# Sparse attention by chunks of 64 queries, two heads in a tile

**Profile.** One profiled execution on the slowest core, in us unless ns is written; L12 is line 12 of the kernel. 1 busy time (PEld: TensorE's weight loads), 2 busy tenths in 40 slices (PEclk: granted clock), 3 DMA queues, 4 the chain that ended last, 5 costly groups with the idle time before them and its releaser, 6 DMA issues. The chain is left out here.

```text
span 811.0 us, 12886 instructions; the slowest of 8 cores (798.6 to 811.0 us)
## 1 busy us (share of the span) xinstructions
PE 715.5 (88%) x4843; PEld 642.3 (79%) x4843; DVE 496.3 (61%) x916; ACT 392.9 (48%) x668; POOL 272.3 (34%) x327
## 2 busy tenths in 40 slices
PE   4969999897867767988999999998889999999994
PEld 4869998776756544755677888997889999999994
DVE  3433543258787899759899986432364666666332
ACT  5654435264463445655554446565254444444442
POOL 0133456243275223300200002920025655656650
PEclk9979999699988789999999989999799999999998
DMA  8667535824631720023000032000708666646741
GB/s 253 216 202 231 179 113 158 242 69 133 171 133 47 170 63 1 1 52 53 20 1 1 1 122 88 1 1 4 205 28 229 178 166 180 182 133 192 187 117 54
DMA packets 113526, 92.76 MB, mean 114 GB/s; under 512 B 18188, under 2 KB 102996, under 8 KB 112728
## 3 DMA queue, kind: packets, MB, share of 16 engines
q1 hardware_dynamic: 113464, 91.93, 40.4%
HBM read 81.82 MB, written 8.00 MB: 111 GB/s over the span
## 5 line engine op out<-in xcount | busy, mean ns | idle before, releaser
L1913 POOL TENSOR_TENSOR fw_w_lo<-fh_stage,fw_w_hi 128x1024 fp32r<-128x1024 f32 (+1 forms) x38 | 111.4, 2932 | 108.6 <-ACT fw_w_hi L1906 108.6
L52 PE MATMUL ff_bank<-fh_h_hi,fw_w_hi 128*128 128x260 f32 x352 | 99.3, 282 | 0.9 <-PEq L77 0.8
L54 PE MATMUL ff_bank<-fh_h_hi,fw_w_lo 128*128 128x260 f32 x352 | 99.4, 282 | 0.0
L53 PE MATMUL ff_bank<-fh_h_lo,fw_w_hi 128*128 128x260 f32 x352 | 99.2, 282 | 0.0
L52 PE MATMUL pj_zp<-pj_wk_hi,pj_xt_hi 128*128 128x304 f32 x256 | 84.5, 330 | 12.0 <-DVE pj_wk_lo L1249 10.4
L1645 ACT ACTIVATE pre_probt<-at_p_t 128x512 f32<-128x512 f32 x96 | 52.3, 596 | 74.2 <-PE at_p_t L1532 74.0
L53 PE MATMUL pj_zp<-pj_wk_lo,pj_xt_hi 128*128 128x304 f32 x256 | 81.8, 320 | 0.0
L54 PE MATMUL pj_zp<-pj_wk_hi,pj_xt_lo 128*128 128x304 f32 x256 | 81.3, 317 | 0.0
L1906 ACT ACTIVATE fw_w_hi<-fh_stage 128x2048 fp32r<-128x2048 f32 (+1 forms) x38 | 64.2, 1689 | 28.0 <-PE ff_bank L54 20.8
L1913 DVE TENSOR_TENSOR fw_w_lo<-fh_stage,fw_w_hi 128x1024 fp32r<-128x1024 f32 (+1 forms) x38 | 45.3, 1193 | 49.2 <-ACT fw_w_hi L1906 49.2
L815 POOL TENSOR_TENSOR pj_xt_lo<-pj_xt,pj_xt_hi 128x1024 fp32r<-128x1024 f32 x15 | 35.8, 2384 | 110.3 <-ACT pj_xt_hi L845 110.2
(11 more groups left out here) (345 smaller groups left out, 1844.5 us busy)
## 6 DMA issues: line engine op xcount, KB each, us to landing
fh_stage<-in_w_gate SPq DMA_DIRECT2D x22, 512.0 KB, 5.7
fh_stage<-in_w_up SPq DMA_DIRECT2D x22, 512.0 KB, 7.0
fh_stage<-in_w_down SPq DMA_DIRECT2D x16, 704.0 KB, 5.5
pj_xt<-in_xT SPq DMA_DIRECT2D x17, 512.0 KB, 5.4
pj_x<-in_x SPq DMA_DIRECT2D x17, 512.0 KB, 4.6
pq_w<-in_w_q SPq DMA_DIRECT2D x11, 512.0 KB, 7.4
wo_raw<-in_w_o SPq DMA_DIRECT2D x8, 512.0 KB, 6.3
out_p_latent<-pj_zk SPq DMA_DIRECT2D x16, 128.0 KB, 1.8
```

The source lines that it names most:

```text
L52: pe.matmul(out, lhs[0], rhs[0], start=start, stop=False)
L53: pe.matmul(out, lhs[0], rhs[1], start=False, stop=False)
L54: return pe.matmul(out, lhs[1], rhs[0], start=False, stop=stop)
L1913: eng.tensor_tensor(self.w_lo[a][:, at], self.stage[a][:, at], self.w_hi[a][:, at].bitcast(F32), ALU.subtract).then_inc(self.s_wlo[half], 1)
```

**Old kernel.**

| | before |
|---|---|
| median of 2 runs | 811.84 us (810.5 to 813.18) |
| profiled execution's own time | 812.81 us |
| span of the slowest core in the profile (core 7) | 811.0 us |
| spans of the other cores | 798.6 to 808.8 us |
| PE busy | 715.5 us (88%) |
| DVE busy | 496.3 us (61%) |
| ACT busy | 392.9 us (48%) |
| POOL busy | 272.3 us (34%) |

**Reference program.**

```python
CHUNK, N_HEADS_B, N_KV_B, HEAD_DIM_B, TOPK_MAX = 64, 8, 2, 64, 256

# group B, for each query
rel = relu(einsum('bqhd,bsd->bqhs', iqb, ik))
score = einsum('bqh,bqhs->bqs', iwb * w_scale, rel)
adm = (qp[:, None] // CHUNK) >= k_chunk[None, :]
top_val, top_idx = top_k(where(adm, score, -inf), 256)
s = einsum('bqjgd,bqnjd->bqjgn', qg, k[top_idx]) * 64 ** -0.5
p = softmax(where(isfinite(top_val), s, -inf))
o_b = einsum('bqjgn,bqnjd->bqjgd', p, v[top_idx])
# both groups
x = x + concat([o_a, o_b]) @ w_o      # then RMSNorm, SwiGLU FFN, residual, RMSNorm
```

**Patch.** Each core now owns four chunks of 64 queries: chunks c and 15-c in block 0, chunks 16+c and 31-c in block 1. The dense slots stay as they are, a block's 128 rows being its two chunks. A sparse tile's 128 rows are now the 64 queries of one chunk for two heads, so that a block has four slots for its first chunk and four for its second: 16 sparse slots as before, with 512, 1024, 1536 and 2048 keys in place of 1024 and 2048. The bias is brought from a block's rows to both halves of a tile by transfers within SBUF (`spread_rows`), the queries are loaded in that layout with runs of 64 in place of 128 elements, the transfer of the second block's bias stands in the middle of the loads of `w_o`, the search's weights are dealt out anew, and in `mix_out` the sparse half of the transposed output is put back in order by cutting each of its copies and subtractions in four.

```diff
         self.n, self.W = n, SEQ // OWN * (n + 1)
+        self.cut()
+    def cut(self):
         self.units = [(a, 512) for a in range(0, self.W, 512)]
-        self.chunks = [(a, 1024) for a in range(0, self.W, 1024)]
+        self.chunks = [(a, min(1024, self.W - a)) for a in range(0, self.W, 1024)]
         self.U, self.C = len(self.units), len(self.chunks)
-        self.pairs = [[u, u + 1] for u in range(0, self.U, 2)]
+        self.pairs = [list(range(u, min(u + 2, self.U))) for u in range(0, self.U, 2)]
...
-    def __init__(self, n, sparse):
+    def __init__(self, n, half=None):
         super().__init__(n)
-        self.sparse = sparse
+        self.sparse, self.half, self.H = half is not None, half, HA
+        if self.sparse:
+            self.H = HB // 2
+            self.W -= (1 - half) * 512
+            self.cut()
...
            "KB": m.sb("KB", [P, NKV, SEQ], F32R)}
+    at["first"] = m.sb("first", [P, SEQ], BF16)
     hi_lo = [[at["KB"][:, a, b * 1024:(b + 1) * 1024].rearrange("p (k n) -> p k n", k=2) for b in range(2)] for a in range(2)]
...
-    H = 8
     blocks = [Block(n) for n in range(OWN)]
-    segs = [Segment(n, sparse) for sparse in (False, True) for n in range(OWN)]
-    slots = [(n, h) for n in range(len(segs)) for h in range(H)]
+    segs = [Segment(n) for n in range(OWN)] + [Segment(n, half) for n in range(OWN) for half in range(2)]
+    slots = [(n, h) for n in range(len(segs)) for h in range(segs[n].H)]
+    slot_no = {slot: s for s, slot in enumerate(slots)}
...
-    MASK_SLOT = [1, 23]
+    MASK_SLOT = [1, 20]
...
     BEFORE_WEIGHTS = 0
-    SEARCH_WEIGHTS = [0] * (INDEX_FILLS + 1) + [0.4] * (len(uses) - INDEX_FILLS - 1) + [2] * 8 + [4.4] * 8 + [1.4] * 7
+    SEARCH_WEIGHTS = [0] * (INDEX_FILLS + 1) + [0.8] * (len(uses) - INDEX_FILLS - 1) + [2.3] * 8 + [4.8] * 8 + [1] * 4
+    SEARCH_WEIGHTS += [0] * (len(uses) + len(slots) - len(SEARCH_WEIGHTS))
     with ExitStack() as ctx:
...
         mask = [pre["mask"], at["mask"]]
+        bias_first = [at["first"][:, 0:512], at["first"][:, 512:SEQ]]
         zero = at["zero"]
...
             def load_q(n):
-                src = scr["qb"].rearrange("(h d) t -> d h t", d=DH)[:, :, n * P:(n + 1) * P]
-                for half_ in range(2):
-                    sp.dma_start(q_lo[n][half_ * DH:(half_ + 1) * DH, :, :].bitcast(F32), src).then_inc(in_q[n], 16)
+                for x in range(2):
+                    src = scr["qb"].rearrange("(h d) t -> d h t", d=DH)[:, :, n * P + x * CHUNK:n * P + (x + 1) * CHUNK]
+                    for half_ in range(2):
+                        to = q_lo[n][half_ * DH:(half_ + 1) * DH, x * HB // 2:(x + 1) * HB // 2, :]
+                        sp.dma_start(to.rearrange("d j (h t) -> d (j h) t", t=CHUNK).bitcast(F32), src).then_inc(in_q[n], 16)
...
                 sp.dma_start(lat_rows[g % 2], rows(io["p_latent"][g * 512:(g + 1) * 512, :])).then_inc(in_lat[g % 2], 16)
+            def spread_rows(n):
+                w = bias_first[n].shape[1]
+                sp.wait_ge(s_mask, n + 1)
+                for half_ in range(2):
+                    sp.dma_start(bias_first[n][half_ * CHUNK:(half_ + 1) * CHUNK, :], chosen[n][0:CHUNK, 0:w]).then_inc(s_first, 16)
+                sp.wait_ge(s_first, 32 * (n + 1))
+                sp.dma_start(chosen[n][0:CHUNK, :], chosen[n][CHUNK:P, :]).then_inc(s_second, 16)
...
-            t_fill.wait(sp, 0, H * segs[0].C)
+            spread_rows(0)
+            t_fill.wait(sp, 0, segs[0].H * segs[0].C)
             sp.dma_start(qa, scr["qa"][:, :, 1 * P:2 * P]).then_inc(in_qa, 16)
-            t_fill.wait(sp, 1, H * segs[1].C)
-            t_pv.wait(sp, 1, H * segs[1].U)
+            t_fill.wait(sp, 1, segs[1].H * segs[1].C)
+            t_pv.wait(sp, 1, segs[1].H * segs[1].U)
             for k in range(KD):
+                if k == KD // 2:
+                    spread_rows(1)
                 sp.dma_start(wo_raw[:, k, :], io["w_o"][k * P:(k + 1) * P, :]).then_inc(s_wo, 16)
...
                     if t.sparse:
-                        mm = stacked(to, t.n, h, KB[:, h // (HB // NKV), a:a + 512])
+                        mm = stacked(to, t.n, t.half * HB // 2 + h, KB[:, 2 * h // (HB // NKV), a:a + 512])
                     else:
...
                     blk = a // P + b
-                    vals = VB[:, blk, h // (HB // NKV), :] if t.sparse else VA_[:, blk, h, :]
+                    vals = VB[:, blk, 2 * h // (HB // NKV), :] if t.sparse else VA_[:, blk, h, :]
                     mm = pe.matmul(to, probt[t_turn.at(n, f) % 2][:, b, :], vals, start=blk == 0, stop=blk == t.W // P - 1)
...
             def high(n):
-                act.wait_ge(in_q[n], 32)
+                act.wait_ge(in_q[n], 64)
                 act.activation(q_hi[n][:, :, :], q_lo[n][:, :, :].bitcast(F32), ACT.Copy).then_inc(s_qhi[n], 1)
...
                 t_pv.wait(act, n, (h + 1) * t.U)
-                a = (t.sparse * HA + h - 3) * (VA + 1)
-                act.activation(sums[:, t.n, a:a + 4 * (VA + 1)], p_o[:, 0:4 * (VA + 1)], ACT.Copy).then_inc(t_sum.sem, 1)
+                to = sums[:, t.n, (h - 3) * (VA + 1):(h + 1) * (VA + 1)]
+                frm = p_o[:, 0:4 * (VA + 1)]
+                if t.sparse:
+                    to = sums[:, t.n, HA * (VA + 1):].rearrange("p (j x d) -> p j x d", x=2, d=VA + 1)[:, :, t.half, :]
+                    frm = frm.rearrange("p (j d) -> p j d", d=VA + 1)
+                act.activation(to, frm, ACT.Copy).then_inc(t_sum.sem, 1)
...
                 if t.sparse:
-                    if h == 0 and c == 0:
-                        dve.wait_ge(s_mask, t.n + 1)
-                    bias = chosen[t.n][:, a:a + w]
+                    if h == 0 and c == 0 and not t.half:
+                        dve.wait_ge(s_first, 32 * (t.n + 1))
+                    if h == 0 and c == 0 and t.half:
+                        dve.wait_ge(s_second, 16 * (t.n + 1))
+                    bias = (chosen if t.half else bias_first)[t.n][:, a:a + w]
                 else:
...
+        def parts(t):
+            _, r, ks = turns[t]
+            if r == 0 or ks.start == 0:
+                return [(slice(0, P), slice(0, P), slice(0, P), COLS[r])]
+            cut = []
+            for x in range(2):
+                for odd in range(2):
+                    into, frm = (slice(y * CHUNK, (y + 1) * CHUNK) for y in (odd, x))
+                    cut.append((into, frm, into, slice(COLS[r].start + x * CHUNK, COLS[r].start + (x + 1) * CHUNK)))
+            return cut
+        hi_done = [sum(len(parts(t)) for t in range(t_ + 1)) for t_ in range(len(turns))]
         @block.sync
...
                     act.wait_ge(s_ot, t)
-                act.activation(ot_hi[:, ks, COLS[r]], frm, ACT.Copy).then_inc(s_ohi, 1)
+                for into, rows, cols, to in parts(t):
+                    src = frm[rows, :, cols] if r else frm
+                    act.activation(ot_hi[into, ks, to], src, ACT.Copy).then_inc(s_ohi, 1)
             act.wait_ge(s_const, 16)
...
             for t, (frm, r, ks) in enumerate(turns):
-                dve.wait_ge(s_ohi, t + 1)
-                dve.tensor_tensor(ot_lo[:, ks, COLS[r]], frm, ot_hi[:, ks, COLS[r]].bitcast(F32), ALU.subtract).then_inc(s_olo, 1)
+                dve.wait_ge(s_ohi, hi_done[t])
+                for into, rows, cols, to in parts(t):
+                    src = frm[rows, :, cols] if r else frm
+                    dve.tensor_tensor(ot_lo[into, ks, to], src, ot_hi[into, ks, to].bitcast(F32), ALU.subtract).then_inc(s_olo, 1)
             dve.wait_ge(s_x, 16)
...
-def own_blocks(core):
-    return core, TP - 1 - core
+def own_chunks(core):
+    n = SEQ // CHUNK // 2
+    return (core, n - 1 - core), (n + core, 2 * n - 1 - core)
...
     bias = np.zeros((OWN, P, SEQ // OWN), np.float32)
-    for n, t in enumerate(own_blocks(core)):
-        q = (t * P + np.arange(P)) // CHUNK
+    for n, pair in enumerate(own_chunks(core)):
+        q = np.repeat(np.array(pair), CHUNK)
         k = (n * (SEQ // OWN) + np.arange(SEQ // OWN)) // CHUNK
```

More of the change, by code:

```diff
@@ L1427, in tally @@
             return Tally(m.sem(name), [per(t) for t in of])
-        t_fill, t_max, t_exp = (tally(x, lambda t: H * t.C, segs) for x in ("scores_filled", "scores_taken", "exp_done"))
-        t_turn, t_pt, t_pv = (tally(x, lambda t: H * t.U, segs) for x in ("probs_turned", "turned_taken", "values_added"))
-        t_sum = tally("sums_taken", lambda t: H // 4, segs)
+        t_fill, t_max, t_exp = (tally(x, lambda t: t.H * t.C, segs) for x in ("scores_filled", "scores_taken", "exp_done"))
+        t_turn, t_pt, t_pv = (tally(x, lambda t: t.H * t.U, segs) for x in ("probs_turned", "turned_taken", "values_added"))
+        t_sum = tally("sums_taken", lambda t: t.H // 4, segs)
         s_ifill, s_relu, s_wtd = m.sem("index_filled"), m.sem("relu_done"), m.sem("rel_weighted")
@@ L1441, in attend_prompt @@
         s_vec = m.sem("vector_steps")
```

(18 more changed lines are left out.)

**Estimate beforehand.** TensorE was taken to bound the sparse slots; savings of 13.5 and 2.6 us less costs of 2.4, 1.5, 1.5 and 2 us (16.1 - 7.4) gave 8.7 us less, 803 us, with a range of 796 to 811 us.

**Effect.** Run time went down by 1.2%.

The changed kernel takes 801.82 us (median of 11 runs, 799.83 to 807.79) against 812.35 us (10 runs, 807.98 to 816.73). The ratio is 0.9878, with a 95% interval from 0.9848 to 0.9908: about 9.9 us are gained, 1.2%. The ratios here are taken over the fast runs, and differ a little from the quotients of the medians: in some runs the cores of one die show a lower granted clock and take longer.

The account below looks back on a forecast made before the run.

Parts of the forecast that it names:

- TensorE bounds the sparse slots: Sparse slots: TensorE sets the pace, so leaving out 4 x 1024 keys at 3.37 us per 1024 saves 13.5 us.
- The narrow slots' excess over the wide slots' rate: Narrow sparse slots: 0.66 us each above the wide rate, 5.3 us in all, halves with half as many, saving 2.6 us.
- The slots of 512 keys lose 0.6 us each: Four sparse slots of 512 keys: 1.7 us of TensorE work is too little to cover the chain, adding 2.4 us.
- the bias 1.5 us: Second block's bias: comes through GpSimd, then a transfer queued behind four loads of w_o, adding 1.5 us.
- The search moved into the fills costs 1.5 us: Ahead of the dense slots: moved search steps fit VectorE's idle time at 340 us but for some 1.5 us.
- The dense slots stay the same: Dense slots: their time was claimed not to change.
- The cut copies and subtractions cost 2 us: In the mix: two copies and two subtractions become eight each of perhaps 0.35 us, on the path, adding 2 us.
- The slower side, a bias 10 us late: Block 1's bias waits 10 us behind w_o loads, 512-key slots lose 1.5 us each: 815 us; over 2% slower 0.03.

**Why the prediction was right.**

The main cause of the measured outcome is the 4 x 1024 key columns that TensorE no longer works through in the sparse slots. With the changed kernel's tiles, dealing of the search and mix kept, but both chunks of a block reading its whole range, the sparse slots took 80.4 us in place of 68.1 us and the kernel 815.57 us, a ratio to the kernel before of 1.0055 in place of 0.9878. The forecast was 803 us, 8.7 us less than before, and 801.82 us were measured, 9.9 us less by the ratio. The cause was right. That the total came so close is in part luck, as the terms were off both ways: by the mean of the cores the sparse slots saved 2.7 us more than their terms said and the dense slots 2.6 us more, while the fills cost 3.3 us more and the mix 0.8 us more.

- **TensorE bounds the sparse slots, and 4 x 1024 columns at 3.37 us per 1024 are worth 13.5 us.** Right in mechanism, misread in the rate. The pitch of 6.74 us was an average that took in one short step of 4.7 us; every later step is 7.08 us, which makes 3.54 us per 1024 keys and 14.2 us for the four. Undoing the ranges gave 12.3 us. The shorter slots hold the rest: those of 512 keys are 2.24 to 2.30 us apart on TensorE in place of 1.77 us, about 2 us for the four.
- **The narrow slots' excess over the wide slots' rate, 0.66 us each and 5.3 us in all, halves.** This step failed, and its 2.6 us came in by luck. Measured from 3.54 us the excess was 0.49 us a slot, and it did not hang on the number of narrow slots: with the new dealing of the search alone, in the old tiles, the sparse slots fell from 83.0 to 80.5 us. Of these 2.5 us, 1.3 lie in the narrow slots, and there only on the six cores whose clock had fallen to 0.75 to 0.86 (28.0 to 29.4 us from the first to the last narrow minimum, 25.8 us on the two cores at full clock, 26.4 us with the new dealing). The other 1.2 us are what the late bias had cost.
- **The slots of 512 keys lose 0.6 us each and the bias 1.5 us.** The first was about right: 2.24 to 2.30 us a slot on TensorE is 0.5 us above the columns' rate, 0.22 us of it a wait for ScalarE's copy of the turned probabilities. The minima of these slots are 3.0 us apart, but VectorE did not hold TensorE there: it ran one scan of 4.43 us, behind which two minima stood in a queue, while TensorE was busy with the last dense slot, and TensorE was busy for 9.56 us of the 10 us from 470 us. The second was wrong: the bias cost nothing, because the choice was made at 483.3 us, 10 us earlier than before, and the transfer landed ahead of its reader. It did not stand behind loads of `w_o` either; the queue had waited 10.7 us for GpSimd's bias. As a whole the stage saved 14.9 us, where the terms for it added up to 16.1 - 3.9 = 12.2 us.
- **The search moved into the fills costs 1.5 us.** This term was mis-sized: it cost 4.0 to 5.4 us (4.8 us by the mean start of the first dense minimum, 5.4 us counted from the first subtraction of a latent tile; 4.0 and 4.7 us in a run that put only the new dealing of the search into the kernel before). VectorE had idle time enough, 10.6 of 20 us, but not where the steps were put: TensorE's one wait for a subtraction queued behind them grew from 1.4 to 4.2 us on the core compared, and from 325 to 360 us TensorE's granted clock was 0.90 or 0.91 on all cores, where it had been 1.00 on seven of eight. The wait is 2.8 us of the cost; the rest goes with the lower clock, though no run holds the two apart. Idle time in a sum says nothing about the place of the one instruction that another engine needs.
- **The dense slots stay the same.** This step failed. They took 2.6 us less (3.3 us on the seven cores whose clock did not fall, and 3.0 us with the new dealing alone). VectorE is busy for 19.4 to 19.5 of 20 us there, and one bit of the search costs 2.34 us for its count and about 0.4 us for what follows, so it is dealt in units of some 2.8 us. On core 0, before, three gaps between minima in the wide dense slots held two steps in place of one, and after, two: 2.8 us less, about what was measured.
- **The cut copies and subtractions cost 2 us.** Right in mechanism: 2.8 us at that place, the wait of TensorE growing from 1.5 to 4.2 us (with the copies and subtractions left whole, so that the heads and chunks of group B are not put back in order, it was 1.5 us again). The pieces of half the partitions and half the columns took 0.38 and 0.43 us and not 0.35 us. An instruction on half the columns, with half the partitions beside it, takes 63% of the time of the whole one (379 of 598 ns). The Trainium skill, "VectorE: DVE Perf Modes", section "The TRN2 errata — SBUF-src ops pay a fixed extra latency per instruction", gives ScalarE from PSUM 172 cycles and the columns over a mode's factor at 1.2 GHz, from which, with a factor of one, an estimate is 570 ns and 357 ns; the trace's 598 and 379 ns agree within 6%.
- **The slower side, a bias 10 us late.** It did not come, but it was near. With the changed tiles and the old dealing of the search, the bias held VectorE for 7.9 us, TensorE's clock was low ahead of this wait and behind it, and the kernel took 816.71 us, a ratio of 1.0064. Of the 16.1 us that the sparse slots were longer there, 6.7 us are the late bias, 6.9 us came ahead of it and 2.5 us behind it. It was late because the choice was made 10 us later, and not for the loads of `w_o`. So the new dealing is worth nothing in the old tiles (0.9994) and 15 us in the new ones. The two parts of the change only work together.

What is left open is +0.8 us behind the mix, in the mean of the cores. No run isolates it; the cores of the kernel before differ by 1.6 us there.

**What to carry to other kernels.**

When a stage is made shorter, list what else has a deadline in it. Here the shorter slots brought forward the deadline of a bias that VectorE makes in small steps, and without moving these steps ahead the kernel lost 5 us in place of gaining 10. Price work moved into idle time by the instruction that the next engine waits for, and not by the idle total, and look at the granted clock behind that wait. Take an engine's rate from steps that repeat: an average that took in the first step gave 6.74 us for a pitch of 7.08 us. And where the saved range is small, count the fixed part of each instruction that a re-layout cuts in pieces, as the four-way cut in the mix took back 2.8 us of 14.9.

**What the runs showed of the hardware.**

Where TensorE ran short of work in a busy stage, its granted clock often fell, and that cost time beyond the wait. In the run with the old dealing in the new tiles, on core 0, VectorE waited 7.9 us for a bias, and TensorE then had 10 us at a granted clock of 0.52, in which 30 matmuls were begun, where the next 20 us have 152. The late bias cost 6.7 us there and the stretch behind it 2.4 us; another 4.0 us were lost ahead of it. The clock did not fall each time: in the kernel before, TensorE was busy for 18.26 us of the 20 us from 460 us on one core, with a clock of 0.83, and for 18.03 us on another, with 1.00. On VectorE, 2048 columns of the scan took 4.43 us, where the count with its comparison took 2.34 us and the comparison alone 1.28 us: the longest of the search's indivisible steps is one that runs only once, and it stands in front of the minimum of the shortest slots.
